# The last expert group's down weights: one long piece for the first input half, three column pieces for the second

## The edit

The first input half of all four down chunks is loaded as one piece in rows of 4 KB and is multiplied into the three banks in a row; the second half comes in three column pieces, and each finishes one bank.

```diff
-PIECES = ((0, 1, 0, 512), (1, 2, 0, 512), (0, 2, 512, 256), (0, 1, 768, 256), (1, 2, 768, 256))
+PIECES = ((0, 1, 0, 1024), (1, 2, 0, 512), (1, 2, 512, 256), (1, 2, 768, 256))
...
-                        down_part(bank[0], *LAST[0], fs=(0,))
+                        for n in range(len(LAST)):
+                            down_part(bank[(0, 1, 4)[n]], *LAST[n], fs=(0,))
                         pe.wait_ge(q["late_loaded1"], 16 * GANG)
                         down_part(bank[0], *LAST[0], fs=(1,))
                         scatter_last(0, 0)
                         pe.wait_ge(q["late_loaded2"], 16 * GANG)
-                        down_part(bank[1], *LAST[1])
+                        down_part(bank[1], *LAST[1], fs=(1,))
                         scatter_last(0, 1)
-                        pe.wait_ge(q["late_loaded3"], 16 * GANG)
-                        down_part(bank[4], *LAST[2], fs=(0,))
                         scatter_last(1, 0)
                         scatter_last(1, 1)
-                        pe.wait_ge(q["late_loaded4"], 16 * GANG)
+                        pe.wait_ge(q["late_loaded3"], 16 * GANG)
                         down_part(bank[4], *LAST[2], fs=(1,))
                         scatter_last(2, 0)
                         scatter_last(2, 1)
```

More of the change, by code:

```diff
@@ L366, in build_layer @@
             "moe_ready", "member_ready", "crowd_ready", "sel_ready", "wsel_ready", "dense_chain", "gath_ready",
-            "ghid_ready", "final_ready", "hT2_ready", "gains_ready", "gains_spread", "gfin_ready", "late_loaded1", "late_loaded2", "late_loaded3", "late_loaded4", "squared", "last_total", "last_in", "last_root", "front_gained", "front_scaled", "dve_chain"]
+            "ghid_ready", "final_ready", "hT2_ready", "gains_ready", "gains_spread", "gfin_ready", "late_loaded1", "late_loaded2", "late_loaded3", "squared", "last_total", "last_in", "last_root", "front_gained", "front_scaled", "dve_chain"]
         q = {n: sem(n) for n in names}
```

## What the kernel has to compute

```python
def hier_moe(h, ...):                     # combine: (tokens, 32), two non-zero weights per token
    ...
    for e in range(N_EXPERTS):
        hid = jax.nn.silu(h @ w_gate[e]) * (h @ w_up[e])      # D_EXPERT = 256
        y = y + combine[..., e:e + 1] * (hid @ w_down[e])     # w_down[e]: 256 x 1024
    return y
...
x = x + hier_moe(h, ...)
return rms_norm(x, norm_final)
```

## Where the time went without the edit

| | before |
|---|---|
| time, median of 3 (lowest to highest) | 639.82 us (639.82 to 640.83) |
| the profiled execution: time / span | 641.12 us / 639.3 us |
| TensorE matmul busy | 600.1 us (94%) |
| VectorE / ScalarE busy | 216.1 us (34%) / 144.6 us (23%) |
| HBM read | 157.07 MB |
| moved per slice of 16 us, slices 34 to 38 of 40 | 421, 420, 420, 422, 390 GB/s |

### Profiler output for the unedited kernel

One profiled execution on the slowest core, in us unless ns is written; L12 is line 12 of the kernel. 1 busy time (PEld: TensorE's weight loads), 2 busy tenths in 40 slices (PEclk: granted clock), 3 DMA queues, 4 the chain that ended last, 5 costly groups with the idle time before them and its releaser, 6 DMA issues.

```text
span 639.3 us, 11809 instructions
## 1 busy us (share of the span) xinstructions
PE 600.1 (94%) x4968; PEld 433.5 (68%) x4968; DVE 216.1 (34%) x586; ACT 144.6 (23%) x366; POOL 19.9 (3%) x23
## 2 busy tenths in 40 slices
PE   7999999999999999999999999998989888977794
PEld 7988887878877777778888888884435424524331
DVE  3152348616344676456211322233110111011022
ACT  3110234042234453444330000001201110110023
POOL 1000000000300103001000000000000000000000
PEclk9999999999999999999999999997999989979798
DMA  8584344741211222112336997978999999999993
GB/s 313 201 330 164 125 145 166 311 145 67 80 55 69 68 68 68 68 29 107 121 99 254 422 420 280 424 316 312 421 421 419 420 420 421 421 420 420 422 390 124
DMA packets 27415, 158.95 MB, mean 249 GB/s; under 512 B 3024, under 2 KB 7264, under 8 KB 9568
## 3 DMA queue, kind: packets, MB, share of 16 engines
q1 hardware_dynamic: 24352, 137.71, 55.2%
q10 hardware_dynamic: 3008, 20.45, 7.7%
HBM read 157.07 MB, written 1.07 MB: 247 GB/s over the span
## 4 chain that ended last, share of the span: by engine, by line
PE 59%; issue 22%; DMA 8%; SPq 5%; DVE 4%; ACT 1%; POOL 0%; POOLq 0%; DVEq 0%; ACTq 0%
PE bank L620 25%; PE bank L1235 7%; DMA ring<-experts 6%; PE bank L1299 4%; SPq L583 4%; PE bank L1244 4%; PE bank L846 3%; PE bank L1308 3%; PE bank L652 2%; PE bank L955 2%; PE bank L984 2%; DMA ring<-front 1%; PE bank L1004 1%; DVE work L1810 1%; PE bank L968 1%
## 5 line engine op out<-in xcount | busy, mean ns | idle before, releaser
L620 PE MATMUL bank<-hT,ring 128*128 128x256 f32 x864 | 199.6, 383 | 0.5 <-ACTq L1447 0.3
L620 PEld LDWEIGHTS bank<-hT,ring 128*128 128x128 f32 x864 | 159.6, 190 | 30.7 <-issue 10.6
L620 PE MATMUL bank<-yT,ring 128*128 128x256 f32 x256 | 55.4, 379 | 0.0
L620 PEld LDWEIGHTS bank<-yT,ring 128*128 128x128 f32 x256 | 48.6, 190 | 6.6
L1299 PE MATMUL bank<-ring,work 128*32 128x512 f32 (+1 forms) x192 | 37.8, 697 | 7.8 <-DMA yT<-experts 6.5
L1810 DVE TENSOR_TENSOR work<-bank,table 128x512 f32<-128x512 f32 (+1 forms) x22 | 11.6, 544 | 94.5 <-PE bank L1244 88.8
L1244 PEld LDWEIGHTS bank<-work,tok 128*128 128x128 f32 x256 | 31.4, 198 | 11.1 <-issue 11.1
L1435 ACT ACTIVATE work<-bank 128x512 f32<-128x512 f32 (+2 forms) x45 | 23.3, 518 | 51.9 <-PE bank L1299 40.8
L1244 PE MATMUL bank<-work,tok 128*128 128x128 f32 x256 | 33.0, 285 | 0.5 <-DVEq L2319 0.5
L1308 PE MATMUL bank<-work 128*128 128x512 f32 (+1 forms) x68 | 30.4, 584 | 1.3 <-ACT work L1435 0.7
L1235 PE MATMUL bank<-ring,work 128*32 128x512 f32 x240 | 30.8, 623 | 0.1
(11 more groups left out here) (258 smaller groups left out, 721.0 us busy)
## 6 DMA issues: line engine op xcount, KB each, us to landing
ring<-front SPq DMA_DIRECT2D x47, 1024.0 KB, 5.1
ring<-experts SPq DMA_DIRECT2D x40, 1024.0 KB, 21.4
work<-experts SPq DMA_DIRECT2D x9, 1024.0 KB, 27.3
ring<-experts ACTq DMA_DIRECT2D x8, 1024.0 KB, 15.1
table<-experts SPq DMA_DIRECT2D x6, 1024.0 KB, 24.3
yT<-experts SPq DMA_DIRECT2D x6, 1024.0 KB, 26.4
hT<-experts SPq DMA_DIRECT2D x4, 1024.0 KB, 22.8
work<-experts ACTq DMA_DIRECT2D x3, 1024.0 KB, 28.0
```

The costliest lines, as they stand in the source:

```text
L620: return first(pe.matmul(o, l, r, start=(k == 0), stop=(k == n - 1)))
```

## Forecast, written ahead of the run

Transfers landing and TensorE's program-order work were taken to bound the tail: landing 624.6 + chain 6.5 = 631.0, 1.4 us later, tail behind unchanged, so 641.2 us, range 640.0 to 642.2.

## On the chip

The edit hardly moved the run time (+0.2%).

| | before | after |
|---|---|---|
| time, median of 17 runs each (lowest to highest) | 640.03 us (639.51 to 641.17) | 641.34 us (640.62 to 643.08) |
| ratio after / before, 95% interval | | 1.002 [1.0013, 1.0028] |
| the profiled execution: time / span | 641.12 us / 639.3 us | 640.62 us / 638.8 us |
| TensorE matmul busy | 600.1 us | 592.9 us |
| DMA packets | 27415 | 26327 |

What follows compares the result with a forecast made beforehand.

Steps and rivals of the forecast that it cites:

- The faster transfers: Last expert transfers at the kernel's tail: longer rows save 0.33 and 0.30 us, third megabyte lands near 624.55 instead of 625.17.
- The chain behind the landing: Work from the third megabyte's landing to the end of the last down product: 6.5 us against 4.4 before.
- the one for VectorE: TensorE gap near 0.3 us after bank 1's scatter, as VectorE does its gain multiply (0.69) and a copy first.
- The other side: Faster case, chance 0.08: less lag between transfer engines, third megabyte lands over 2 us earlier, about 638.8 us.
- The tail behind the last down product: What follows the last down product to the kernel's end: claimed unchanged.

## Review

### Why the prediction was right

Main cause of the measured outcome: the change puts the second product of bank 0 (the first 512 output columns), ScalarE's copy of it and the first scatter behind the landing of the third of the last 4 MB of weights, where they have to be done in a chain. Before, they were just hidden: the first scatter ended at 625.14 us (624.01 + 1.13), 0.03 us ahead of that landing. From that landing to the end of the last down product 6.56 us now pass, against 4.36 before. The faster transfers give 0.60 us back. This is shown from both sides: with the old transfers and only the wait moved ahead of bank 0 (and TensorE kept busy), the kernel took 642.65 us against 640.34; with the new transfers and bank 0 made independent of the third megabyte (its second product multiplied from the first half's rows, so that its columns were not the down product) it took 639.65 against 640.34.

- Time: 641.2 us was forecast, with 640.0 to 642.2 as the range; 641.34 was measured. It was forecast to be slower, and the ratio's interval, 1.0013 to 1.0028, lies wholly above 1, small as the change is. The 1.4 us forecast stands against 1.3 in the times and 1.60 in the two traces, counted from the product on the last gate and up chunk.
- The faster transfers were to bring the third megabyte 0.62 us earlier: 0.60 measured. Of that, 0.33 was laid to the 4 KB rows; with the first half put back into 2 KB rows the landing came 0.31 us later. The other 0.30 was laid to the third megabyte in rows of 2 KB instead of 1 KB: that kernel's landing still came 0.29 us earlier than before (8.14 us after the start of the product on the last gate and up chunk, against 8.43). The rate estimated at 410 GB/s for the 4 KB rows was 400 to 410. The Trainium skill (DMA: Bandwidth & Descriptors, Specifications) puts the smallest transfer for line rate at 512 B; the rows here differ from that: 347 GB/s at 1 KB, 385 at 2 KB, 400 to 410 at 4 KB and some 420 in whole chunks with 8 KB rows. The rows of 1 and 2 KB came in transfers of 256 KB alike, those of 4 and 8 KB in transfers of 512 KB and 1 MB, so from 2 KB on row length and transfer size are not told apart.
- The chain behind the landing was to last 6.5 us against 4.4: 6.56 against 4.36. Its terms came out as 1.07 for the product, 0.72 for the gap at ScalarE's copy and 1.12 for the scatter.
- The step whose worth was sized too small is the one for VectorE, a gap of about 0.3 us ahead of the scatter of bank 1. As idle time of TensorE it was 0.28 us, as forecast. But with VectorE's copies put ahead of its gain multiplies the chain became 0.55 us shorter, from 6.56 to 6.01: without the gap the three scatters overlap as well (1.92 us for the three in a row). In the times this could not be told from zero (641.39 us, 0.5 to 2.0 us over the kernel before). The sum did not suffer, since it priced the scatters one by one.
- The other side, fewer and longer rows that take away lag between the transfer engines and land the third megabyte over 2 us earlier, did not come: the landing moved by 0.60 us, what the rates by row length give. By the forecast's own chain of 6.5 us a landing 2 us earlier would only have made the two kernels even; its 638.8 us needed some 3 us.
- The tail behind the last down product was to stay: 9.72 us before and 9.62 after, from its end to the end of the span.

### What to carry to other kernels

When the last transfers are split into pieces, count from the landing of each piece what the engines still have to do in a chain behind it, through every copy and scatter, and not only when the bytes arrive. A piece that lets the first output finish early can be worth more than a faster stream, if the work of that output then hides under the pieces still to come: here 0.6 us of transfers were paid for with 2.2 us of chain. An ablation that adds a wait on TensorE needs its clock looked at before its time is believed.

### What the runs showed of the hardware

- A wait of 2.96 us for transfers was followed by a granted clock of 0.50 (1.2 GHz). It fell while the first product after the wait ran, at about 624.2 us, and came back to 1.00 at about 631.0 us. The same wait with 2.43 us of filler matmuls in it left the clock at 1.00, and the kernel took 2.3 us more than the kernel before (642.65 against 640.34) instead of 5.6 (645.44 against 639.81). The Trainium skill (TensorE: Matmul & The Clock Gate, HAM oscillation) tells of a kernel in which waits for transfers bring the half clock back; the granted clock of 0.50 here agrees. The changed kernel's own waits of 0.94 and 0.47 us left the clock at 1.00.
- The start of the product on the last gate and up chunk differed by 2 us between two executions, but the wait from there to the third megabyte repeated within 0.1 us: 8.43, 8.46 and 8.51 us in the three traces with the old pieces, 7.83 and 7.84 in the two that waited for it with the new ones. Differences of a few tenths of a microsecond were read from the traces in this way, where the intervals from medians of 6 to 17 runs were about 1 us wide or more.
